# Two more places for raw weights, and another order in which the places are reused, in a hybrid attention / mLSTM block with a gated feed-forward layer

## The edit

Two more raw places are made (W_raw6), laid over wT, the mLSTM weights; they are free when the last of the four sw tiles has been computed from wT. The merged activations mT_hi, mT_lo and mT_late, which lay there, move to the start of the region of the attention scores (kT_lo, prob; later sw and then the feed-forward's tanh_g and glu). The number of raw places from "fox" on becomes 21. Their order is now given by two tables: EXT_FIRST for the first use of each place (the same 15 places as before first, then base places 0 and 1, the two new ones, and base places 2 and 3), and EXT_CYCLE for every later turn, in which places of slots that are split early stand ahead of those of whole slots. Three semaphores are merged or left out to make room for the two new ones.

```diff
-RAW_EXT = RAW_KV + RAW_PROB + 3
+RAW_LATE = 2
+RAW_EXT = RAW_KV + RAW_PROB + 3 + RAW_LATE
 EXT_FROM = FIRST["fox"]
-EXT_PLACE = (12, 13, 4, 5, 0, 6, 1, 7, 14, 2, 3, 8, 9, 10, 11)
+EXT_FIRST = (16, 17, 8, 9, 4, 10, 5, 11, 18, 6, 7, 12, 13, 14, 15, 0, 1, 19, 20, 2, 3)
+EXT_CYCLE = (16, 17, 8, 9, 18, 4, 10, 6, 5, 11, 7, 12, 1, 19, 20, 2, 13, 14, 15, 0, 3)
...
 def _raw_at(n):
     if n < EXT_FROM:
         return n % RAW_BASE
-    i = (n - EXT_FROM) % (RAW_BASE + RAW_EXT)
-    return RAW_BASE + EXT_PLACE[i] if i < RAW_EXT else i - RAW_EXT
+    i = n - EXT_FROM
+    return EXT_FIRST[i] if i < len(EXT_FIRST) else EXT_CYCLE[(i - len(EXT_FIRST)) % len(EXT_CYCLE)]
...
+            with ExitStack() as mixed:
+                mT_hi = sb("mT_hi", [P, KT // 2, P], F32R, where=mixed)
+                mT_lo = sb("mT_lo", [P, KT // 2, P], F32R, where=mixed)
+                mT_late = sb("mT_late", [P, KT // 2, P], where=mixed)
...
             with ExitStack() as late:
-                mT_hi = sb("mT_hi", [P, KT // 2, P], F32R, where=late)
-                mT_lo = sb("mT_lo", [P, KT // 2, P], F32R, where=late)
-                mT_late = sb("mT_late", [P, KT // 2, P], where=late)
-                sb("mT_", [P, KT // 2 * P], where=late)
+                W_raw6 = sb("W_raw6", [P, RAW_LATE, SLOT], where=late)
...
-            return W_raw2[:, at, :] if at < RAW_PROB else (W_raw3, W_raw4, W_raw5)[at - RAW_PROB][:]
+            if at < RAW_PROB:
+                return W_raw2[:, at, :]
+            at -= RAW_PROB
+            return (W_raw3, W_raw4, W_raw5)[at][:] if at < 3 else W_raw6[:, at - 3, :]
...
-        xT_in = [sem(f"xT_in{k}") for k in range(KT)]
+        xT_in = [None] + [sem(f"xT_in{k}") for k in range(1, KT)]
...
-            act.wait_ge(M_stored, 16)
+            act.wait_ge(rows_stored, 32)
...
                     elif j < RAW_KV + RAW_PROB + 2:
                         sp.wait_ge(pass_mm, 8 * len(PASSES))
+                    elif j < RAW_EXT - RAW_LATE:
+                        sp.wait_ge(score_mm, FOX_HEADS)
                     else:
-                        sp.wait_ge(score_mm, FOX_HEADS)
+                        sp.wait_ge(sw_set, ML_HEADS)
                 sp.dma_start(raw(n), w_slots[n]).then_inc(raw_in[RAW_AT[n]], 16)
```

More of the change, by code:

```diff
@@ L389, in hybrid_block @@
         sumsq, rooted, rstd_set = sem("sumsq"), sem("rooted"), sem("rstd_set")
-        rstd_turn, rstd_rows_set, rstd_stored, rstd_in = (sem("rstd_turn"), sem("rstd_rows_set"), sem("rstd_stored"),
+        rstd_turn, rstd_rows_set, rows_stored, rstd_in = (sem("rstd_turn"), sem("rstd_rows_set"), sem("rows_stored"),
                                                           sem("rstd_in"))
-        M_stored, M_in = sem("M_stored"), sem("M_in")
+        M_in = sem("M_in")
         act_hi, act_lo, own_set = sem("act_hi"), sem("act_lo"), sem("own_set")
@@ L1032, in _ @@
                     act.wait_ge(rstd_rows_set, 1)
-                    act.dma_start(rstd_row.rearrange("(t p) -> t p", p=P), rstd_rows[:]).then_inc(rstd_stored, 16)
+                    act.dma_start(rstd_row.rearrange("(t p) -> t p", p=P), rstd_rows[:]).then_inc(rows_stored, 16)
                 if 5 <= t < OWN:
                     split_hi(FIRST["kb"] + t - 5)
-            act.wait_ge(rstd_stored, 16)
+            act.wait_ge(rows_stored, 16)
             act.dma_start(rstd_bc[:], rstd_row.partition_broadcast(P)).then_inc(rstd_in, 16)
@@ L1055, in _ @@
             act.activation(em[ml_rows, :], em[ml_rows, :], ACT.Exp, scale=-1.0).then_inc(gate_a, 1)
-            act.dma_start(M_row, rows_z[ml_rows, OWN * P:SEQ]).then_inc(M_stored, 16)
+            act.dma_start(M_row, rows_z[ml_rows, OWN * P:SEQ]).then_inc(rows_stored, 16)
             split_hi(9)
```

## What the kernel has to compute

```
def hybrid_mixer(x, ...):
    h = rms_norm(x, g_mix)
    proj = h @ w_in                      # qa ka va fa qb kb vb ib fb ob ga gb
    ya = fox_attention(qa, ka, va, logf_a)
    hb = mlstm_chunkwise(qb, kb, vb, logi_b, logf_b)
    yb = head_layer_norm(hb, g_mlstm_h) * sigmoid(ob)
    merged = sigmoid(ga) * (ya @ w_fox_out) + sigmoid(gb) * (yb @ w_mlstm_out)
    return merged @ w_o

def swiglu_ffn(x, g_ffn, w_gate, w_up, w_down):
    h = rms_norm(x, g_ffn)
    return (silu(h @ w_gate) * (h @ w_up)) @ w_down

x = x + hybrid_mixer(x, ...)
x = x + swiglu_ffn(x, ...)
```

## The kernel as it stood

| | before |
|---|---|
| time, median of 3 runs (lowest to highest) | 402.34 us (401.68 to 403.7) |
| time of the profiled execution | 402.38 us |
| its span, slowest core (core 3) | 400.6 us |
| spans of the 8 cores | 396.1 to 400.6 us |
| granted TensorE clock, mean of each core | 0.999 to 1.000 of full speed |
| busy: TensorE, its weight loads | 392.8 us (98%), 321.8 us (80%) |
| busy: VectorE, ScalarE, GpSimd | 265.0 us (66%), 216.1 us (54%), 60.4 us (15%) |
| moved by DMA | 78.06 MB, mean 195 GB/s |
| a W_lo split on VectorE, a W_hi split on ScalarE | 1226 ns, 1056 ns on average |

### Its profile

How to read it: one execution, slowest core, us unless ns; L and a number is a source line. 1 busy time by engine, 2 the same in 40 slices (tenths; PEclk the granted TensorE clock), 3 DMA queues, 4 the chain that set the end, 5 groups by cost and what they waited for, 6 DMA issues and landing times.

```text
span 400.6 us, 5078 instructions; the slowest of 8 cores (396.1 to 400.6 us)
## 1 busy us (share of the span) xinstructions
PE 392.8 (98%) x2005; PEld 321.8 (80%) x2005; DVE 265.0 (66%) x307; ACT 216.1 (54%) x266; POOL 60.4 (15%) x56
## 2 busy tenths in 40 slices
PE   7999999999999999999999999999999999999987
PEld 6888878888888889888887788897567888888875
DVE  3550033454899313957549977878777999999882
ACT  4566550811132341405468676447739998786750
POOL 1140361020513010794110000100000000000000
PEclk9999999999999999999999999999999999999999
DMA  7999655013110205730435769899598999999921
GB/s 192 306 335 332 194 111 169 2 58 99 55 48 5 74 32 173 221 107 2 138 124 162 260 210 287 248 345 282 173 301 283 338 332 346 315 327 333 337 85 54
DMA packets 24408, 78.06 MB, mean 195 GB/s; under 512 B 4040, under 2 KB 5228, under 8 KB 24384
## 3 DMA queue, kind: packets, MB, share of 16 engines
q1 hardware_dynamic: 22856, 76.25, 59.2%
q10 hardware_dynamic: 1032, 0.86, 1.3%
q0 software_dynamic: 496, 0.62, 0.7%
HBM read 77.12 MB, written 0.53 MB: 194 GB/s over the span
## 4 chain that ended last, share of the span: by engine, by line
PE 72%; DVE 16%; DMA 7%; ACT 3%; issue 1%; SPq 0%; DVEq 0%; ACTq 0%
DVE W_lo L446 12%; PE PS L465 7%; PE PS L466 7%; PE PS L467 7%; DMA W_raw<-w_slots 5%; PE PS L478 4%; PE PS L479 4%; PE PS L480 4%; PE PS L533 4%; PE PS L534 4%; PE PS L541 4%; PE PS L776 3%; PE PS L503 2%; PE PS L505 2%; PE PS L504 2%; PE PS L688 2%
## 5 line engine op out<-in xcount | busy, mean ns | idle before, releaser
L446 DVE TENSOR_TENSOR W_lo<-W_raw,W_hi 128x1024 fp32r<-128x1024 f32 x104 | 123.4, 1226 | 43.9 <-ACT W_hi L985 43.8
L985 ACT ACTIVATE W_hi<-W_raw 128x1024 fp32r<-128x1024 f32 x113 | 116.1, 1056 | 63.3 <-DMA W_raw<-w_slots 18.9
L465 PE MATMUL PS<-W_hi,actT_hi 128*128 128x512 f32 x128 | 49.9, 390 | 0.0
L466 PE MATMUL PS<-W_lo,actT_hi 128*128 128x512 f32 x128 | 49.8, 389 | 0.0
L467 PE MATMUL PS<-W_hi,actT_lo 128*128 128x512 f32 x128 | 49.8, 389 | 0.0
L446 POOL TENSOR_TENSOR W_lo<-W_raw,W_hi 128x1024 fp32r<-128x1024 f32 x9 | 25.6, 2843 | 100.6 <-ACT W_hi L985 100.5
L908 PE MATMUL PS<-W_hi,h_hi 128*128 128x512 f32 (+1 forms) x96 | 36.6, 382 | 0.0
L910 PE MATMUL PS<-W_hi,h_lo 128*128 128x512 f32 (+1 forms) x96 | 35.7, 372 | 0.0
L909 PE MATMUL PS<-W_lo,h_hi 128*128 128x512 f32 (+1 forms) x96 | 35.7, 371 | 0.0
L467 PEld LDWEIGHTS PS<-W_hi,actT_lo 128*128 128x128 f32 x128 | 24.0, 188 | 5.0
L465 PEld LDWEIGHTS PS<-W_hi,actT_hi 128*128 128x128 f32 x128 | 24.0, 188 | 5.0
(11 more groups left out here) (246 smaller groups left out, 705.0 us busy)
## 6 DMA issues: line engine op xcount, KB each, us to landing
W_raw<-w_slots SPq DMA_DIRECT2D x125, 512.0 KB, 9.2
X<-x SPq DMA_DIRECT2D x8, 512.0 KB, 13.0
xT<-x_by_dim SPq DMA_DIRECT2D x6, 512.0 KB, 9.2
xT<-x_by_dim SPq DMA_DIRECT2D x3, 256.0 KB, 6.2
W_raw<-w_slots SPq DMA_DIRECT2D x2, 256.0 KB, 5.4
rstd_bc<-rstd_row ACTq DMA_DIRECT2D x1, 512.0 KB, 7.2
x_own<-x SPq DMA_DIRECT2D x1, 512.0 KB, 10.5
G_raw<-w_gates SPq DMA_DIRECT2D x1, 448.0 KB, 8.4
```

The source lines that it names most:

```text
L446: return engine.tensor_tensor(lo, raw(n), hi.bitcast(F32), ALU.subtract)
L465: pe.matmul(PS[:, t, :], actT_hi[:, k, tok], hi[:, cols], start=k == 0, stop=False)
L466: pe.matmul(PS[:, t, :], actT_hi[:, k, tok], lo[:, cols], start=False, stop=False)
L985: act.activation(parts(n)[0], raw(n), ACT.Copy).then_inc(hi_set, 1)
```

## On the chip

The kernel needs nearly the same time, 0.29% less.

| | before | after |
|---|---|---|
| time, median of 22 runs each (lowest to highest) | 402.09 us (400.61 to 403.7) | 400.86 us (399.89 to 402.91) |
| ratio | | 0.9971, 95% interval 0.9957 to 0.9984 |
| span of the slowest core in the profiled execution | 400.6 us (core 3) | 398.1 us (core 6) |
| mean of the 8 spans | 398.2 us | 397.3 us |
| busy: TensorE, VectorE, ScalarE | 392.8, 265.0, 216.1 us | 391.6, 264.0, 216.5 us |

The kernel became 0.3% faster, 1.2 us by the medians. The one profiled execution of each shows 2.5 us between the slowest cores, more than the typical gain; the mean over the cores fell by only 0.8 us.

What follows compares the result with a forecast made beforehand. TensorE was taken to bound the feed-forward stage, the weight stream close behind. Slowest core: 400.6 - 1.6 = 399.0 us, but cores 5 and 6 were at 399.0 us already, so 402.3 - 1.4 = 400.9 us; range 399.6 to 402.4 us.

Steps and rivals of the forecast that it cites:

- The feed-forward stage is bound by TensorE: Between 320 and 380 us TensorE is busy throughout, 92 instructions in every 20 us, with DMA share 0.99 to 1.00.
- The wait for aT_lo vanishes: From 240 us to the end, slowest core: TensorE's 1.6 us wait for aT_lo vanishes with earlier data.
- the 0.3 us wait for a W_lo may go too: From 240 us to the end, slowest core: TensorE's 0.3 us wait for a W_lo may also go.
- About 3 us of the idle transfer time is filled: Between 280 and 300 us, about 3 of 4.4 us idle transfer time is filled; last weights land about 3 us earlier.
- The slowest core gains 1.4 us: Whole kernel: slowest core gains about 1.4 us, as cores 5 and 6 are at 399.0 us already; 402.3 - 1.4 = 400.9 us.
- The other side: Mix and normalisation steps delayed, or an early load waits: one 2 us TensorE wait gives 404.4 us; slower by over 0.5%: 0.09.

## Looking back

### Why the prediction was right, and where a step was off

The cause of the measured outcome: the stream of weights ends about 5 us earlier (3.3 to 5.7 us over the cores), which ends a wait of TensorE near the end of the kernel. There VectorE came late to aT_lo, the low part of the down projection's operand, because it was still waiting for and splitting late weights. TensorE waited there for 1.6 us on the slowest core of the kernel before, and for 0 us on every core of the changed one in its traced execution. With two raw places fewer than before, the wait was 1.6 to 3.3 us on all cores and the kernel took 405.69 us, 1.3% more than the 400.54 us of the kernel before beside it. With the old places and each feed-forward load into a used place cut to half, no core had the wait, and the kernel stood at a ratio of 0.9980 (0.9957 to 1.0002) to the kernel before, against the change's 0.9971 (0.9957 to 0.9984); by its time alone this run is not told apart from the kernel before.

The size of the gain is less well shown than its kind. In one trace of the kernel before the wait is there on four cores, in a second on one, with 1.0 us. And the changed kernel may not be free of late waits in every execution: in its three slowest of 22, with 401.58, 402.74 and 402.91 us, one or two cores had a mean granted clock of 0.995 or 0.996, and the kernel with two places fewer shows 0.996 on cores with waits of 1.9 to 3.0 us. So had 3 of 20 executions of the kernel before in the later comparisons. None of these was traced, so what lowered the clock in them is open.

- *The feed-forward stage is bound by TensorE, the stream close behind; most of an earlier stream is worth nothing.* Right. TensorE issues 92 instructions per 20 us before and after, and from its first mLSTM projection matmul to its last gate and up matmul it took 105.2 or 105.3 us on every core, before, after, with half of each late load and with two places fewer.
- *The wait for aT_lo vanishes, the 0.3 us wait for a W_lo may go too.* The first is right on all eight cores of the traced execution. The second stayed at 0.3 us. It lies at 280 us, in the fox projection: VectorE finished yb, the normalised mLSTM output, at 278.8 us and went on to this split with no idle time, so the split waited for VectorE and not for its weights.
- *About 3 us of the idle transfer time is filled and the last weights land about 3 us earlier.* This is the term that was mis-sized. Of the 4.4 us of idle transfer time between 280 and 300 us, 3.2 us were filled on core 3, but the stretches on both sides gave 2.2 us more, and the transfer left after 376 us fell by 5.7 us on core 3 and by 4.8 us in the mean of the cores. I had counted one stretch and one releaser, the matmuls of the slots used whole. It did not touch the time, since less was already enough: the two places alone, with 1.1 to 4.1 us of transfer left after 376 us, and the order alone, with 1.4 to 4.2 us, gave ratios of 0.9964 and 0.9953, no worse than the whole change's 0.9971, and their intervals overlap.
- *The slowest core gains 1.4 us, as others stand at 399.0 us; 402.3 - 1.4 = 400.9 us.* The medians differ by 1.2 us, and 400.86 us was measured. That the number was met so closely is in part luck. Core 3 at 400.6 - 1.6 = 399.0 us and the others at 399.0 us give a gain of 1.6 us, and the 0.2 us taken off have no source. The 1.6 us are one execution's: on core 3 the end of the kernel became 2.0 us shorter, while the second trace of the kernel before has only 1.0 us of the wait on its slowest core. And the 402.3 us were the median of 3 runs, where 22 gave 402.09 us. The reason given holds in part: a gain on the one core with the longest late wait is cut by the next slowest core. But the 399.0 us were those of one execution, not a floor: these two, cores 5 and 6, stood at 397.9 and 398.1 us in the trace after. Core 6 had itself waited 0.7 us for aT_lo. At the start of the kernel it had waited 1.6 us for VectorE's share of actT_hi, an operand of the first products; in the later trace it waits there 1.0 us in all for ScalarE's share of actT_hi and for actT_lo. Such waits for the first operands add up to 0 to 1.7 us on single cores in the two traces, and no run here ties them to the change: the last gate and up matmul started, in the mean of the cores, at 385.6 and 385.0 us in the two traces of the kernel before and at 385.4 us in the changed one.
- *The other side: new waits of TensorE through a denser stream, 404.4 us.* It did not come. No new wait above 0.3 us appears after 240 us in the changed kernel but that for t_ga, the tanh of the attention's gate (0.5 us on core 3, 0.7 us on core 6), and that one was 0.6 us on core 0 and 0.8 us on core 6 before. (The 404.4 us are 0.1 us more than 402.3 us and a wait of 2 us.)

Whether the moved tensors and merged semaphores give a small part is open: alone they measured 0.9989, with an interval of 0.9975 to 1.0004 that allows nothing and also, at its edge, most of the gain; the plain medians, 401.06 against 400.93 us, show nothing. In its one trace no core waits for aT_lo, as in the changed kernel, but VectorE still idles up to 1.4 us for late weights, where it idles 0.2 us in the changed one, and 3.3 to 6.8 us of transfer are left after 376 us. With the kernel before showing the wait on one core only in its second trace, this does not decide whether the moves helped to end it.

The Trainium skill, in "DMA: Bandwidth & Descriptors", section "Anatomy of one DMA — SWDGE (gpsimd) path", says that DMA engines do not wait on semaphores and that a wait happens on the issuing sequencer before dispatch. That fits the queue seen here: one place that is not free holds back every load behind it. With the order of reuse alone changed, the queue's wait on the matmuls fell from 16.4 to 9.8 us and the stream ended earlier with no place added.

### What to carry to other kernels

In a queue that issues in program order, the place of a slot matters as much as the number of places: a place that is held long by a slot used in place stops every load behind it, so send the next loads to places in the order in which they come free. Then ask who waits for the earlier data. If the consumer is busy throughout, only its waits at the end of the stream can be won, and the first part of the change that reaches them takes all of the gain. And read such a gain from all cores and from more than one trace: a wait that sits just at the edge is there in one execution and gone in the next.

### What the runs showed that was not expected

A wait of 3.25 us on TensorE cost more than itself. With two raw places fewer than in the kernel before (17, in a fixed cycle; 405.69 us), TensorE of core 0 stood idle from 386.2 to 389.4 us, and the clock granted to it fell (stretches: PE busy (x count), PEld, DVE, ACT, POOL, granted clock, DMA share, GB/s):

```profile
386.00:388.00 2.00, 0.17 (x2) 0.00 (x0) 1.99 (x2) 1.88 (x4) 0.00 (x0) 1.00 0.03 12
388.00:390.00 2.00, 0.58 (x1) 0.50 (x2) 2.00 (x4) 0.98 (x2) 0.00 (x0) 0.69 0.00 0
390.00:392.00 2.00, 2.00 (x6) 1.54 (x5) 0.89 (x2) 0.00 (x0) 0.00 (x0) 0.50 0.00 0
392.00:394.00 2.00, 2.00 (x7) 1.56 (x6) 0.42 (x1) 0.39 (x1) 0.00 (x0) 0.50 0.03 8
394.00:396.00 2.00, 2.00 (x7) 1.57 (x6) 0.00 (x0) 0.00 (x0) 0.00 (x0) 0.60 0.00 0
396.00:398.00 2.00, 2.00 (x10) 1.63 (x10) 0.00 (x0) 0.00 (x0) 0.00 (x0) 1.00 0.00 0
```

The clock was 0.50, the lower level of 1.2 GHz, from 390 to 394 us and back at 1.00 after 396 us. Meanwhile 512-column matmuls started every 0.43 us instead of every 0.23 us. From 389.4 to 395.4 us it issued 13 of them, which at 0.20 us more each is 2.6 us more than at full clock; so the 3.3 us of waiting became about 6 us on the slowest core: from its last gate and up matmul to its last down matmul it took 15.1 us, against 8.8 us on a core without the wait. Without those 2.6 us, 0.6% of the span, the ratio of 1.0134 would by estimate have been near 1.007, where 1.004 to 1.010 was expected. The length of the wait alone does not tell whether the clock falls. In the same execution core 1 waited 1.9 us and was granted 0.50 between 388 and 390 us, while core 5 waited 2.8 us and kept 1.00 up to 398 us; in the kernel before, the wait of 1.6 us on core 3 left the clock at 1.00. The Trainium skill, in "TensorE: Matmul & The Clock Gate", section "Wait — 56ns, not 53.3ns?", gives 426.7 ns from start to start for 512 columns at 1.2 GHz, and this trace agrees with 0.43 us; for 2.4 GHz it gives 215.7 ns, where these fp32r matmuls, each with its own weight load, took 0.23 us.
